# Inverse square roots by a power on GpSimd, with the gate's last addition on GpSimd as well

**Profiler page.** The page is one execution under the profiler, slowest core; times in us unless marked ns, Lnnn a source line. Parts: engine busy times, 40 slices in busy tenths (PEclk is TensorE's granted clock), DMA queues, the critical chain, the costliest instruction groups (busy, mean ns, idle before and its releaser), DMA issues.

```text
span 857.8 us, 14342 instructions; the slowest of 8 cores (848.9 to 857.8 us)
## 1 busy us (share of the span) xinstructions
PE 725.4 (85%) x4080; PEld 330.9 (39%) x4080; DVE 445.2 (52%) x833; ACT 328.7 (38%) x585; POOL 63.6 (7%) x99
## 2 busy tenths in 40 slices
PE   1889999999879889986999599799968799999761
PEld 0234444343324334432455254345424344454330
DVE  0422357844565863642644258773436657744355
ACT  2613344243442215546433243353343322233433
POOL 3200000000100300000000000000001000000000
PEclk9989999999989989997999799999989799999986
DMA  8789624452452455722699926264134154610014
GB/s 217 139 173 194 133 50 74 74 80 34 72 91 50 74 83 139 172 38 43 121 200 231 262 67 167 50 84 82 30 50 74 31 103 95 128 33 1 1 50 175
DMA packets 32122, 85.06 MB, mean 99 GB/s; under 512 B 4768, under 2 KB 17568, under 8 KB 30368
## 3 DMA queue, kind: packets, MB, share of 16 engines
q0 software_dynamic: 13392, 45.85, 32.7%
q1 hardware_dynamic: 17792, 29.90, 12.9%
q10 hardware_dynamic: 864, 8.39, 2.6%
HBM read 107.50 MB, written 11.86 MB: 139 GB/s over the span
## 4 chain that ended last, share of the span: by engine, by line
PE 51%; DVE 18%; issue 12%; ACT 9%; DMA 6%; SPq 2%; DVEq 2%; ACTq 1%
PE bank L338 16%; PE bank L403 13%; PE bank L412 8%; PE bank L428 5%; DVE at L722 4%; DVE h L725 3%; PE bank L363 3%; PE bank L347 3%; ACT at L555 3%; DMA Z<-glu_s 2%; DVE dt L764 2%; DMA Z<-glu 2%; DMA h<-xp 2%; PE bank L418 2%; DVE rows L616 2%
## 5 line engine op out<-in xcount | busy, mean ns | idle before, releaser
L338 PE MATMUL bank<-rows,wring 128*128 128x512 bf16 (+1 forms) x1280 | 257.1, 358 | 13.9 <-ACT at L517 3.4
L338 PEld LDWEIGHTS bank<-rows,wring 128*128 128x128 bf16 x1280 | 116.1, 100 | 148.0 <-issue 37.7
L412 PE MATMUL bank<-rows,wring 128*128 128x512 bf16 (+1 forms) x640 | 142.1, 367 | 26.9 <-ACT at L555 26.9
L403 PE MATMUL bank<-rows,wring 128*128 128x512 bf16 (+1 forms) x640 | 120.4, 349 | 2.2 <-DVE dt L675 1.7
L472 ACT ACTIVATE stat<-h 128x512 bf16<-128x512 f32 (+1 forms) x104 | 56.2, 553 | 152.3 <-DVE h L725 137.5
L722 DVE SCALAR_TENSOR_TENSOR at<-at,bank 128x512 f32<-128x512 f32 x80 | 48.5, 606 | 110.3 <-ACT at L555 107.7
L412 PEld LDWEIGHTS bank<-rows,wring 128*128 128x128 bf16 x640 | 60.1, 102 | 99.3 <-issue 46.5
L805 POOL DMA_DIRECT2D wring<-wts x82 | 43.6, 534 | 630.7 <-PE bank L338 344.2
L428 PE MATMUL bank<-rows,wring 128*128 128x512 bf16 (+1 forms) x320 | 71.9, 369 | 13.6 <-DVE rows L616 12.8
L403 PEld LDWEIGHTS bank<-rows,wring 128*128 128x128 bf16 x640 | 57.2, 98 | 64.2 <-issue 5.7
L716 DVE TENSOR_TENSOR h<-bank,h 128x512 f32<-128x512 f32 x80 | 46.6, 607 | 60.9 <-PE bank L403 56.7
(11 more groups left out here) (92 smaller groups left out, 559.6 us busy)
## 6 DMA issues: line engine op xcount, KB each, us to landing
wring<-wts POOLq DMA_DIRECT2D x82, 512.0 KB, 5.9
Z<-glu SPq DMA_DIRECT2D x64, 135.0 KB, 6.7
wide<-xp SPq DMA_DIRECT2D x2, 2048.0 KB, 10.5
y_p<-h ACTq DMA_DIRECT2D x4, 1024.0 KB, 7.6
h<-xp ACTq DMA_DIRECT2D x2, 2048.0 KB, 10.9
y_p<-h SPq DMA_DIRECT2D x4, 1024.0 KB, 3.9
Z<-glu_s SPq DMA_DIRECT2D x16, 151.5 KB, 9.1
h<-xp SPq DMA_DIRECT2D x4, 512.0 KB, 14.5
```

The lines of the kernel that those rows point to most:

```text
L338: mm = pe.matmul(b[:, 0:T(t)], lhsT=wt(t, chunk, k), rhs=src[:, k, 0:T(t)], start=(k == 0), stop=(k == 7))
L403: mm = pe.matmul(b[:, 0:T(t)], lhsT=wt(t, chunk, k), rhs=yc(t)[:, k, 0:T(t)], start=(k == 0), stop=(k == 7))
L412: mm = pe.matmul(b[:, 0:T(t)], lhsT=wt(t, (f"gate{l}", oc), k), rhs=hb(t)[:, k, 0:T(t)], start=(k == 0), stop=(k == 7))
```

**Old kernel.**

| what | value |
|---|---|
| median of 2 runs | 862.95 us (858.87 to 867.03) |
| the profiled execution: its time, its span | 859.37 us, 857.8 us |
| mean granted clock, of full speed | 0.941 to 0.950 by core |
| busy: TensorE, VectorE, ScalarE, GpSimd | 725.4, 445.2, 328.7, 63.6 us |
| TensorE waited for ScalarE's squares (column sums), 14 times | 37.2 us |
| TensorE waited for the gate's Tanh, 23 times | 26.9 us |
| TensorE waited for VectorE's scaling of rows, 13 times | 12.8 us |
| gates of layer 0, second group: 597 to 661 us | TensorE 51.3, VectorE 31.45, ScalarE 25.39 us busy |
| Ln of a norm, 512 columns (x12) | 597 ns |

**Computes.**

```python
def _rmsnorm(x, g):
    y = x * lax.rsqrt(jnp.mean(x * x, axis=-1, keepdims=True) + EPS)
    return y * g
def _layernorm(x, g, b):
    mu = jnp.mean(x, -1, keepdims=True); var = jnp.mean(jnp.square(x - mu), -1, keepdims=True)
    return (x - mu) * lax.rsqrt(var + EPS) * g + b
...
for i in range(2):                      # layer 0 even, layer 1 odd
    hn = _rmsnorm(h, norm_g[i])
    # even: gated short conv, and GLU -> conv of width 31 -> _layernorm -> silu; odd: pooling windows 2/4/8/16 minus the token, a map per group
    h = h + out                         # output projection, 1024 x 1024
    pe = einsum('btk,kd->btd', p[i], ple_proj[i])                   # k = 256
    h = h + pe * sigmoid(einsum('btd,de->bte', h, ple_gate[i]))     # the gate
y = _rmsnorm(h, final_norm_g)
```

**Patch.** The lines with Ln and Exp(-0.5 x) become one pass of ScalarE that copies the mean plus EPS to SBUF, and a `pow` with -0.5 on GpSimd; all hand-placed table loads go. The gate's addition into `h` moves from VectorE to GpSimd; its factor 0.5 is applied beforehand to the embedding `pT` on VectorE (`half`). The difference of the window of 2 (items m = 0 and 1 of `u`) moves to GpSimd too. In ORDER the roots of (1,2) and (3,0) come one step later, and the reload of `x` for tiles 2 and 3 is cut in four. GpSimd goes on issuing the weight loads, in the same order of items.

```diff
         def root(which):
-            act.preload_act_table_set(LOGEXP)
             for t, n in which:
...
-                act.activation(out=rt[i][:, 0:T(t)], in_=sbank(("ss", t, n))[:, 0:T(t)], func=AF.Ln, bias=EPS, scale=1.0 / 1024.0).then_inc(*up("ln", (t, n)))
-            for t, n in which:
-                r = rt[c.where("rt", (t, n))]
-                act.wait_ge(*past("ln", (t, n)))
-                act.activation(out=r[:, 0:T(t)], in_=r[:, 0:T(t)], func=AF.Exp, scale=-0.5).then_inc(*up("root", (t, n)))
-            act.preload_act_table_set(PLAIN)
+                act.activation(out=rt[i][:, 0:T(t)], in_=sbank(("ss", t, n))[:, 0:T(t)], func=AF.Identity, bias=EPS, scale=1.0 / 1024.0).then_inc(*up("ln", (t, n)))
         def lnroot(t):
-            act.preload_act_table_set(LOGEXP)
...
-            act.activation(out=rt[i][:, 0:T(t)], in_=at[c.where("at", ("var", t))][:, 0:T(t)], func=AF.Ln).then_inc(*up("lnl", t))
-            act.wait_ge(*past("lnl", t))
-            act.activation(out=rt[i][:, 0:T(t)], in_=rt[i][:, 0:T(t)], func=AF.Exp, scale=-0.5).then_inc(*up("lnr", t))
-            act.preload_act_table_set(PLAIN)
+            act.activation(out=rt[i][:, 0:T(t)], in_=at[c.where("at", ("var", t))][:, 0:T(t)], func=AF.Copy).then_inc(*up("lnl", t))
...
         # VectorE
         def gate(t, l, oc):
...
             dve.scalar_tensor_tensor(out=x, in0=x, scalar=1.0, in1=bank(("ple", t, l, oc))[:, 0:T(t)], op0=ALU.add, op1=ALU.mult).then_inc(*up("gp", (t, l, oc)))
-            dve.wait_ge(*past("gp", (t, l, oc)))
-            dve.wait_ge(*past("hb", (t, l, oc)))
-            dve.scalar_tensor_tensor(out=hx, in0=x, scalar=0.5, in1=hx, op0=ALU.mult, op1=ALU.add).then_inc(*up("hend", (t, l, oc)))
+        def half(t, l):
+            p = pT[su(t)][:, :, 0:T(t)]
+            dve.wait_ge(*past(f"pin{su(t)}", (t, l)))
+            dve.tensor_scalar(out=p, in0=p, scalar1=0.5, scalar2=None, op0=ALU.mult).then_inc(*up("half", (t, l)))
...
         # GpSimd
         def gate(t, l, oc):
+            x, hx = at[c.where("at", ("tg", t, l, oc))][:, 0:T(t)], h[su(t)][:, oc, 0:T(t)]
+            pool.wait_ge(*past("gp", (t, l, oc)))
+            pool.wait_ge(*past("hb", (t, l, oc)))
+            pool.tensor_tensor(out=hx, in0=x, in1=hx, op=ALU.add).then_inc(*up("hend", (t, l, oc)))
...
         def u(t, m):
+            if m < 2:
...
+                pool.tensor_tensor(out=flat(t, stat[su(t)][:, m, 0:T(t)]), in0=prev, in1=u_new(t, m), op=ALU.subtract).then_inc(*up("pd20" if t == 0 else "pd2", (t, m)))
...
+        def power(r, done):
+            pool.tensor_tensor(out=r, in0=r, in1=minus_half[:].broadcast_to([128, r.shape[1]]), op=ALU.pow).then_inc(*done)
+        def root(which):
+            for t, n in which:
+                pool.wait_ge(*past("ln", (t, n)))
+                pool.wait_ge(*past("ones", 0))
+                power(rt[c.where("rt", (t, n))][:, 0:T(t)], up("root", (t, n)))
+        def lnroot(t):
+            pool.wait_ge(*past("lnl", t))
+            power(rt[c.where("rt", ("b", t))][:, 0:T(t)], up("lnr", t))
```

More of the change, by code:

```diff
@@ L15 @@
 NSLOT = 8
-PLAIN, LOGEXP = "silu_and_others", "natural_log_exp_and_others"
 class Counts:
@@ L141, in order @@
         else:
-            extra = ([(i, [("scale", 3, 0, 2 * i + 2), ("scale", 3, 0, 2 * i + 3)]) for i in range(3)] + [(1, sums(1, 2, range(4, 8)) + [("root", ((1, 2),))])]
-                     + spread("scale", 0, 2, (3, 5, 7, 9)) + [(6, [("store", 0, 0)]), (10, [("store", 0, 1)]), (16, [("again", 2)])]
-                     + spread("scale", 1, 2, (11, 13, 15, 17)) + [(14, [("store", 1, 0)]), (18, [("store", 1, 1)]), (24, [("again", 3)])])
+            extra = ([(i, [("scale", 3, 0, 2 * i + 2), ("scale", 3, 0, 2 * i + 3)]) for i in range(3)] + [(1, []), (2, sums(1, 2, range(4, 8)) + [("root", ((1, 2),))])]
+                     + spread("scale", 0, 2, (3, 5, 7, 9)) + [(6, [("store", 0, 0)]), (10, [("store", 0, 1)]), (24, [("again", 2, 3)])] + [(18 + 2 * q, [("again", 2, q)]) for q in range(3)]
+                     + spread("scale", 1, 2, (11, 13, 15, 17)) + [(14, [("store", 1, 0)]), (18, [("store", 1, 1)]), ] + [(26 + 2 * q, [("again", 3, q)]) for q in range(4)])
         o += staggered(even_steps(a), [even_steps(u) for u in more], 4, extra)
-        o += staggered([[("out", a, 0, k)] for k in range(8)], [[[("out", u, 0, k)] for k in range(8)] for u in more], 8)
+        o += staggered([[("out", a, 0, k)] for k in range(8)], [[[("out", u, 0, k)] for k in range(8)] for u in more], 8, [(7, [("half", u, 0) for u in [a] + more])])
         o += gates(a, more, 0, spread("scale", a, 1, (11, 12, 13, 14)))
@@ L150, in order @@
         o += staggered(odd_steps(a), [odd_steps(u) for u in more], 6, extra)
-        extra = []
+        extra = [(7, [("half", u, 1) for u in [a] + more])]
         if ph == 0:
-            extra = ([(0, [("early", 2)])] + spread("square", S, 0, (1, 2, 3, 4)) + [(5, sums(S, 0, range(8)))]
+            extra = extra + ([(0, [("early", 2)])] + spread("square", S, 0, (1, 2, 3, 4)) + [(5, sums(S, 0, range(8)))]
                      + spread("square", 2, 0, (8, 9, 10, 11)) + [(10, sums(2, 0, range(4))), (12, sums(2, 0, range(4, 8)) + [("root", ((S, 0), (2, 0)))])]
@@ L158, in order @@
             o += gates(a, more, 1, [(0, [("early", 3)])] + spread("scale", S, 0, (1, 2, 3, 4)) + spread("square", 3, 0, (10, 11), 4)
-                       + [(12, sums(3, 0, range(8)) + [("root", ((3, 0),))]), (15, [("scale", 3, 0, 0), ("scale", 3, 0, 1)])])
+                       + [(13, sums(3, 0, range(8)) + [("root", ((3, 0),))]), (15, [("scale", 3, 0, 0), ("scale", 3, 0, 1)])])
         else:
@@ L228, in emit @@
     onesb = sb("onesb", [128, 128], BF16); c512 = sb("c512", [128, 128], BF16)
+    minus_half = sb("minus_half", [128, 1])
     first16 = sb("first16", [128, 16]); start = sb("start", [128, 2])
@@ L299, in x_there, with pooled @@
         return past("hend", (t, n - 1, k))
+    def pooled(t, m):
+        return past("pd2" if m < 2 else "pd", (t, m))
     def ph(t):
@@ L415, in gate @@
             b = take(("ple", t, l, oc), ("gp", (t, l, oc)))
-            pe.wait_ge(*past(f"pin{su(t)}", (t, l)))
+            pe.wait_ge(*past("half", (t, l)))
             for k in range(2):
@@ L438, in map_ @@
                 for k in range(2):
-                    pe.wait_ge(*past("pd", (t, 2 * gr + k)))
+                    pe.wait_ge(*pooled(t, 2 * gr + k))
                     mm = pe.matmul(b[:, 0:T(t)], lhsT=wt(t, ("map", m), k), rhs=stat[su(t)][:, 2 * gr + k, 0:T(t)], start=(k == 0), stop=(k == 1))
@@ L561, in u @@
                     act.wait_ge(*past("keep", (2 * ph(t) + 1, m - 4)))
-                    act.wait_ge(*past("pd", (2 * ph(t) + 1, m - 4)))
+                    act.wait_ge(*pooled(2 * ph(t), m - 4))
+                    act.wait_ge(*pooled(2 * ph(t) + 1, m - 4))
                 else:
@@ L579, in store, with again @@
                 act.dma_start(out=y_p[t, :, half * 2048:(half + 1) * 2048], in_=h[t][:, 4 * half:4 * half + 4, :].rearrange("p k t -> p (k t)")).then_inc(*up(f"yst{t}a", t, 16))
-        def again(t):
-            act.wait_ge(*past(f"yst{t - 2}a", t - 2))
-            act.dma_start(out=h[su(t)][:].rearrange("p k t -> p (k t)"), in_=xp[t]).then_inc(*up(f"again{t}", t, 16))
+        def again(t, q):
+            if q == 0:
+                act.wait_ge(*past(f"yst{t - 2}a", t - 2))
+            act.dma_start(out=h[su(t)][:, 2 * q:2 * q + 2, :].rearrange("p k t -> p (k t)"), in_=xp[t, :, 1024 * q:1024 * (q + 1)]).then_inc(*up(f"again{t}", t, 16))
         stages = {"square": square, "root": root, "store": store, "again": again, "g": g, "z": z, "conv": conv, "cg": cg, "az": az, "lnvar": lnvar, "lnroot": lnroot,
                   "lnx": lnx, "out": out, "gate": gate, "u": u, "zz": zz}
-        act.preload_act_table_set(PLAIN)
         act.wait_ge(*past("par", 0))
@@ L718, in gate @@
         def gate(t, l, oc):
-            x, hx = at[c.where("at", ("tg", t, l, oc))][:, 0:T(t)], h[su(t)][:, oc, 0:T(t)]
+            x = at[c.where("at", ("tg", t, l, oc))][:, 0:T(t)]
             dve.wait_ge(*past("tg", (t, l, oc)))
@@ L736, in u @@
                     dve.wait_ge(*past("keep", (1, m)))
-                dve.wait_ge(*past("pd", (t + 1, m - 4)) if m >= 4 else past("xn", (t + 1, 3)))
+                dve.wait_ge(*pooled(t + 1, m - 4) if m >= 4 else past("xn", (t + 1, 3)))
+                if m >= 4:
+                    dve.wait_ge(*pooled(t, m - 4))
                 if m < 4:
@@ L748, in u @@
             dst = flat(t, stat[su(t)][:, m, 0:T(t)])
[L749 to L756, removed]
+            if gr > 0:
+                dve.wait_ge(*past("psum", (t, 1, 7)))
                 x = take(("win", t, m), ("pd", (t, m)))
@@ L782, in vector_program @@
         stages = {"scale": scale, "g": g, "conv": conv, "ax": ax, "bg": bg, "az": az, "lnvar": lnvar, "lnx": lnx, "yb": yb,
-                  "out": out, "gate": gate, "u": u, "map": map_}
```

(19 more changed lines are left out.)

**Predicted.** In the four stages of gates a serial chain of tanh, product, addition and square, not TensorE, sets the pace. 863 + 30 (chain) + 22 (exposed roots) - 10 (freed engines) = 905 us, range 868 to 945.

**Outcome.** Change in run time: +153.4%.

| kernel | median us | ratio to before, 95% interval |
|---|---|---|
| before | 862.95 (858.87 to 867.03) | 1 |
| with the change | 2194.53 (2192.23 to 2196.83) | 2.534 (2.503 to 2.564) |

The kernel is two and a half times slower, by 1,331.6 us.

A forecast was written before the change was run, and what follows sets the result against it.

The forecast's parts named there:

- The price of the power: Roots inside stages of gates: no row has a power; taken as four to six plain passes, about 5 us, even.
- Where the power is exposed: Where VectorE waits for the root, the latency of 2.5 us becomes 5.6 in about seven places: 22 us.
- the queue: Inside stages the power holds GpSimd and the next addition, while ScalarE is held 0.6 us, not 3.8: even.
- The moved addition: Gate's addition on GpSimd, 0.9 to 1.4 us against 0.69: 0.47 us more for 64 large gates, 30 us.
- The freed engines: VectorE without 49 us of additions and ScalarE without 34 table loads give back some 10 us elsewhere.
- The way to the other side: Power 1 us, addition 0.9: chain grows 13, four inner roots return 3 each, seven exposed 1 each, engines 15; 842 us.
- The direction: Whole kernel: slower by over 2% with chance 0.77, within 2% 0.14, faster by over 2% 0.09.
- The longer chain of the gates: Serial tanh, product, addition, square chain in four stages, 2.94 us per product, grows by 30 us through GpSimd's slower addition.

**Why the prediction was wrong.**

The cause of the outcome is the power itself: over 512 columns it takes 82 us on GpSimd, and the 16 of that size with four over 128 columns are 1,394 us. With the one word changed, a multiplication in the power's place, the kernel took 870.6 us instead of 2,194.5: the power costs 1,324 us of time.

- **The price of the power: this step failed.** The prediction found no row for a power and put it, without a reason for that number, at four to six plain passes of GpSimd, about 5 us. It is 82 us, about 78 passes of 1.06 us. What the prediction built on that number fell with it: inside the stages of gates the power was to be even with the two table loads, logarithm and exponential that it replaces (3.8 us), and it cost 82 us each time. The range, 868 to 945 us, has room only for a power known to within a few passes. The plain passes in the trace gave its lower bound; there was no row for an upper one, and the range had to say so.
- **Where the power is exposed: too few places.** The prediction counted about seven roots that VectorE waits for and took the rest as even. With a power of 82 us hardly anything is hidden: the powers took 1,376 us beyond plain passes (1,394.3 less some 18.5), and the time grew by 1,324 us, 96% of that. Part of the growth goes with the waits: TensorE's clock was 0.68 to 0.70 of full speed instead of about 0.95 with a multiplication, and its busy time rose from 719.0 to 760.5 us. Two mechanisms bring the power to the end, each bringing most of the price by itself. With the power alone, and additions left on VectorE, the kernel took 2,129.3 us: the scaling waits for the root. With the roots computed on ScalarE as before and a power that nobody reads, it took 2,040.5 us: additions and weight loads stand behind it in GpSimd's queue. The prediction named the queue, "it holds GpSimd and with it the next addition", but set it off in full against what ScalarE was freed of.
- **The moved addition: right in mechanism, a little small.** It said 0.47 us more in a chain that sets the pace of 64 large gates, 30 us. With logarithm and exponential back on ScalarE, everything else of the change kept, the kernel was 39.8 us slower than before; from one gate's product on VectorE to the next it was 3.54 us instead of 2.94 us, 0.60 us more for each of 64.
- **The freed engines: about 10 us.** The prediction freed VectorE of 49 us; its busy time fell by 33 us, among other things because the halving of the embedding was added (3.4 us) and its scalings grew longer (the 48 large ones into `rows` from 33.2 to 39.2 us). With logarithm and exponential back on ScalarE that relief left no trace in the time, as the longer chain accounts for 38.4 of the 39.8 us. ScalarE's relief was worth more: with a multiplication of 1.06 us in the power's place the kernel took 870.6 us against 899.4 us with table loads, logarithm and exponential, 28.8 us less.
- **The way to the other side did not exist.** The prediction said that a power of one plain pass, with an addition of 0.9 us, would end at 842 us. With a multiplication of 1.06 us in its place the kernel takes 870.6 us, 1.2% above the kernel before (interval 1.0% to 1.4%), and its addition takes 1.26 us. The 0.36 us by which that exceeds 0.9 make 23 us in 64 gates, an estimate, of the 28.6 us between 842 and 870.6. So with this addition even a power at the price of a plain pass would not have made the change faster.
- **The direction** (slower by over 2%, with 0.77) held, but the reasons given carry little of it. The longer chain of the gates, the forecast's largest term, is some 39 of 1,332 us, and with a plain pass for the power the whole change came out within 2%. A power of 5 us, about 4 us more at seven exposed roots, would have made it some 899 us, an estimate. The measured direction was decided by the very term that was mis-sized, and that it lay on the forecast side is in part luck.

**What to carry to other kernels.**

An operation for which the trace has no row has no upper bound either: a GpSimd pass of the same shape is 1.06 us as a multiplication and 82 us as a power, so time the operation by itself first, or widen the range until it covers the number of such passes times a duration far above a plain one. Look at what else stands in the queue of the engine that gets the long instruction, here additions and weight loads: it stops even what doesn't need the result. And where engines work in turn on one chain, a step moved to an idle engine with a slower pass lengthens the chain by the difference (0.57 us of 0.60 here), however much work it takes off the busy engine.

**What the runs showed of the hardware.**

- GpSimd's power goes by columns: 20.7 us for 128, 41.2 us for 256, 82.0 us for 512, on all of 128 partitions, with the kernel's values and in the run on a buffer of its own alike. All 128 partitions of `rt` hold the same 512 numbers here, which would be four columns if they were spread over the partitions; what a power of that form takes wasn't tried.
- VectorE's scaling of a 128x512 tile, with both `h` and `rt` in SBUF, took at most 753 ns before and up to 1,760 ns with the additions on GpSimd; the mean of the 48 large ones into `rows` went from 746 to 872 ns with the additions moved and no power. The additions beside it took up to 1.58 us instead of 1.26. This is the group of these 48 in the kernel with logarithm and exponential back on ScalarE:

```profile
L623 DVE SCALAR_TENSOR_TENSOR rows<-h,pars,rt 128x512 bf16<-128x512 f32 x48 | 39.2, 872 | 22.1 <-ACT rt L491 13.3 <-ACT wide L574 8.8
```

The Trainium skill's page "SBUF — State Buffer", section "SBUF: two separate sides", says that a VectorE instruction with two SBUF inputs and a GpSimd instruction that reads SBUF exclude each other for the whole instruction. For the additions the trace agrees: in the changed kernel the pair of scalings that begins at 631.12 us lasts 2.42 us instead of 1.41, and the addition in between, from 631.43, 1.57 instead of 1.26, as if scaling, addition and scaling took turns. In the gates with these scalings the distance of the products is 3.86 us instead of 3.54 (630.52 to 634.38). For the power the measurement differs from the page: with the power that nobody reads, one over 128 columns ran from 749.23 us for 20.75 us on GpSimd, reading SBUF, and VectorE's pairs of 128x512 scalings with two SBUF inputs that began at 750.53 and 752.46 us took 1.42 and 1.41 us, as without it. So a power does not shut VectorE out for its whole length.
- An addition of 128x512 f32 took 1.26 us on GpSimd and 0.69 us (with a multiplication by a constant in it) on VectorE, a ratio of 1.8. The Trainium skill's page "GPSIMD Engine Reference", section "Performance versus the Vector engine", gives 1.96 for an addition over 2,048 columns; the ratio here is a little lower.
